# A ten-stage transformer kernel: the root of the norm on ScalarE, masks in one pass, own slots for one stage's modulation weights, and a new order at the stage passages

## The chip, the cores and the metric

The kernel runs on 1 core of one Trainium2 chip, as one launch. The metric is device time in microseconds. The core has a matrix engine (TensorE, PE), VectorE (DVE), ScalarE (ACT), GpSimd (POOL) and SyncE (SP), whose queue issues the weight loads here. Each engine runs its own instruction stream in order; they meet by semaphores.

## The reference

Two transformer blocks of depth 2 in float32 follow each other, on 256 tokens of 1024 channels. Cut to what the change touches:

```python
def rms_norm(x, g):
    return x * lax.rsqrt(jnp.mean(x * x, axis=-1, keepdims=True) + EPS) * g

def first_block(x, c, ...):          # layer 0: conv + fox attention, layer 1: nsa attention
    mods = einsum('bd,lde->lbe', silu(c), ada_w) + ada_b
    for layer in range(2):
        sh1, sc1, g1, sh2, sc2, g2 = jnp.split(mods[layer], 6, axis=-1)
        h = modulate(rms_norm(x, norm_g[layer, 0]), sh1, sc1)
        x = x + g1 * mixer(h)
        h = modulate(rms_norm(x, norm_g[layer, 1]), sh2, sc2)
        x = x + g2 * peer_ffn(h, ...)      # 16384 experts, all of them multiplied through
    return x

def second_block(x, ...):
    for i in range(2):
        x = x + 0.5 * swiglu(rms_norm_2(x, ffn1_norm[i]), ...)
        h = rms_norm_2(x, mix_norm[i])
        y_ssd, y_att = ssd_mixer(...), dilated_attention(q, k, v)   # 16 heads
        x = x + jnp.concatenate([y_ssd, y_att], axis=-1) @ w_out[i]
        x = x + 0.5 * swiglu(rms_norm_2(x, ffn2_norm[i]), ...)
    return x

def attention(...):                   # the form common to fox, nsa and the dilated one
    s = q @ k * scale (+ bias); s = where(mask, s, -inf)
    p = exp(s - max(s)); p = p / sum(p)
```

## The kernel before

The ten stages run one after the other in this order: mix0 (conv and fox attention), peer0, mix1 (nsa attention), peer1, ffnA0, ssd0, ffnB0, ffnA1, ssd1, ffnB1. X, 256 rows by 1024, stays on chip as two tiles of 128 rows (t = 0, 1).

**Weights.** Every weight comes in tiles of 128x1024 float32 (512 KB), in the order of the list `c.stream`. `sync_program` (L532) loads them on SP's queue into RING, which has five slots (`NR`); the load of tile n waits until tile n - 5 is used. ACT makes HI, a copy of the tile in PE's reduced float format (`hi_upto`, L510), and DVE, in places POOL, makes LOW, what is left of the tile (`lo_upto`, L523). PE multiplies three times: HI by the high half of the activations, HI by their low half, LOW by their high half. HI has four slots.

**Modulation.** `ada`, the weights of the modulation, has pieces of eight such tiles. They are spread as background work over the stages by `modulation_plan`: per piece a first step (POOL loads and clears an accumulator), eight slots (`modulation_vector`, L575: DVE multiplies a tile by a column of silu(c) and adds it up, no HI or LOW) and a last step (`modulation_tensor`: four matmuls of 512 columns, L604, or sixteen of one column, L610). The pieces 2, 3, 4 and 8 (`OWN`, L310) don't come through RING: they go to separate places in the arena of mix0 (nine) and mix1 (four), on the same SP queue, behind a given ring load (L539). The five pieces 6, 7, 9, 10, 5 belong to peer0: from its tile pv0 64 on, every loop has a step, and the 40 tiles go through RING, so that there the ring carries pu, pv and ada by turns. A loop of peer projects one pu tile (L820, L823) and multiplies one pv tile in (L2021).

**Attention.** `attention_vector` works through items (a head and 128 queries, 384 scores in PSUM): in fox 8, in mix1 32, in ssd0 and ssd1 16 each. DVE adds the mask to the scores (L1206; in ssd L1209 in two parts, with a scale) and writes them to SBUF, then takes the negated maxima of the first 128 and the last 256 columns (L1213, L1214). ACT exponentiates with the maximum as its bias (`exps`, L1156 or L1159). DVE inverts the sums (L1229) and, in nsa, applies the gate (L1233); in ssd it also multiplies by a multiplicity (L1225, one fused pass of multiply and sum). POOL scales the weights (L1252, L1253), PE turns them (L1062), ACT copies the turned ones (L1135), PE multiplies them by the values (L1076, L1079). PE's program interleaves these steps over two pairs of items and a slot of four output projections (L880).

**The stage passage.** The last two tiles of a stage go through `last_slots` (L847): matmuls into y's four quarters q = 2t + hf (row tile t, column half hf), then `residual_vector` on DVE adds each quarter to X (L927, or L933 and L936 where the modulation has a gate: mix and peer). `norm_squares` on ACT sums the squares of row tile 0 (L660) and of the halves of row tile 1 (L664), `norm_pool` on POOL makes the two reciprocal roots (L675 to L685), `norm_rows_vector` on DVE and L667 on ACT scale the rows (L692, L694), PE transposes them (`norm_tensor`, L722, eight for each row tile, with dummy transposes L702 ahead of and between them that keep PE busy), and ACT and DVE apply the norm's gain and modulation to the turned columns (`norm_scalar` L738, L740, L748; `norm_vector` L759, L761 for the high half, L770, L775 for the low half). The projection of the next stage begins (L788, L791 for two tiles, then L796 with the low halves).

Between the quarters 1 and 2 the DVE of the stage that ends runs `lo_upto` up to the second tile of the next stage:

```python
for t in range(2):
    if t and s != STAGES[-1]:
        lo_upto(dve, c, "dve", c.halved[c.turn[c.first_tile(STAGES[STAGES.index(s) + 1])] + 1])
    for hf in range(2):
        q = 2 * t + hf
```

## Time and profile before

| | us |
|---|---|
| three runs | 3279.09, 3284.2, 3280.8 |
| median | 3280.8 |
| profiled execution | 3282.07 |
| its span | 3280.2 |
| PE busy | 3183.9 (97%) |
| DVE busy | 2567.5 (78%) |
| ACT busy | 1675.3 (51%) |
| POOL busy | 479.8 (15%) |
| DMA | 177 GB/s mean, 581.97 MB |

The span is the profiler's, from first to last instruction; 1.87 us of the execution lie around it. The median belongs to the unprofiled runs. A row of the timeline reads: start in us, length in us, engine, line, operation, output and inputs, count; in brackets the idle of the engine ahead of it and what ended that idle. Where a line has several instructions in a row, the length is of all.

### The profile page before, as it was taken

How to read it: one execution, taken by the hardware profiler on the slowest of the kernel's cores; microseconds unless marked ns; L12 is line 12 of the kernel's file. 1: busy time of each engine (PE TensorE's matmuls, PEld its weight loads, DVE VectorE, ACT ScalarE, POOL GpSimd, SP SyncE). 2: the span in 40 equal slices, each digit the busy share in tenths (PEclk: the TensorE clock that was granted, in tenths of full speed). 3: DMA queues.
4: the chain of work that ended last, by engine and by line, in shares of the span. 5: the costliest groups of instructions: out<-in, count | busy, mean ns of one | idle time of the engine just before them, and what ended most of it. 6: DMA issues, size and time to landing. Idle time of an engine off the chain costs nothing.

```text
span 3280.2 us, 52817 instructions
## 1 busy us (share of the span) xinstructions
PE 3183.9 (97%) x20371; PEld 2743.3 (84%) x20371; DVE 2567.5 (78%) x4318; ACT 1675.3 (51%) x2679; POOL 479.8 (15%) x361
## 2 busy tenths in 40 slices
PE   6899999999999889999999999999999999999999
PEld 6789987888888669997788888889878888888787
DVE  7879999888877569999977667758777677687775
ACT  3454555444454464555554555446654444565543
POOL 1168100000000257600000000001140000022300
PEclk9999999999999899999999999999999999999999
DMA  9435445577766225545566555555335555544354
GB/s 333 165 125 181 148 162 172 187 263 239 261 212 237 84 66 168 168 147 169 171 206 221 186 192 174 189 173 173 122 123 186 187 180 189 174 143 139 124 191 167
DMA packets 160518, 581.97 MB, mean 177 GB/s; under 512 B 18448, under 2 KB 20240, under 8 KB 160144
## 3 DMA queue, kind: packets, MB, share of 16 engines
q1 hardware_dynamic: 156528, 569.69, 52.3%
q10 hardware_dynamic: 3168, 8.35, 0.7%
q8 instruction: 164, 2.69, 0.3%
q0 software_dynamic: 576, 0.57, 0.1%
q14 instruction: 82, 0.67, 0.1%
HBM read 576.96 MB, written 1.05 MB: 176 GB/s over the span
## 4 chain that ended last, share of the span: by engine, by line
PE 87%; DVE 8%; issue 2%; ACT 2%; DMA 1%; POOL 1%; ACTq 0%; DVEq 0%; POOLq 0%
PE P L2021 21%; PE P L820 16%; PE P L880 12%; PE P L1998 11%; PE P L823 8%; PE P L809 7%; PE P L1984 2%; DVE LOW L523 1%; DVE ssd_a L2828 1%; PE P L788 1%; PE P L847 1%; PE P L905 1%; DVE mix_a L575 1%; PE P L1076 1%; PE P L791 1%
## 5 line engine op out<-in xcount | busy, mean ns | idle before, releaser
L523 DVE TENSOR_TENSOR LOW<-RING,HI 128x1024 fp32r<-128x1024 f32 x884 | 1082.2, 1227 | 205.6 <-ACT HI L510 204.8
L510 ACT ACTIVATE HI<-RING 128x1024 fp32r<-128x1024 f32 x988 | 1037.1, 1052 | 373.7 <-DMA RING<-in_pu 106.3
L820 PE MATMUL P<-HT,HI 128*128 128x512 f32 x2368 | 593.6, 392 | 0.5 <-ACT HI L510 0.4
L820 PEld LDWEIGHTS P<-HT,HI 128*128 128x128 f32 x2368 | 433.0, 188 | 88.9 <-issue 3.7
L823 PEld LDWEIGHTS P<-HT,LOW 128*128 128x128 f32 x2368 | 323.0, 190 | 23.1
L823 PE MATMUL P<-HT,LOW 128*128 128x256 f32 x2368 | 330.2, 282 | 0.0
L1998 PE MATMUL P<-HT,HI 128*128 128x256 f32 x2048 | 282.2, 285 | 0.0
L523 POOL TENSOR_TENSOR LOW<-RING,HI 128x1024 fp32r<-128x1024 f32 x104 | 251.5, 2424 | 87.2 <-ACT HI L510 78.3
L1998 PEld LDWEIGHTS P<-HT,HI 128*128 128x128 f32 x2048 | 258.4, 191 | 0.1
L809 PE MATMUL P<-HT,HI 128*128 128x256 f32 x1792 | 245.7, 291 | 9.0 <-DVE ssd_a L2862 4.8
L809 PEld LDWEIGHTS P<-HT,HI 128*128 128x128 f32 x1792 | 227.6, 195 | 19.9 <-issue 7.9
L831 DVE TENSOR_REDUCE peer_a<-P 128x256 f32<-128x512 f32 x128 | 88.0, 688 | 93.4 <-PE P L823 93.4
L2304 DVE TENSOR_TENSOR peer_a<-peer_a 128x256 f32<-128x256 f32 x256 | 159.4, 623 | 1.0 <-ACT peer_a L2092 1.0
L675 POOL TENSOR_SCALAR STAT<-STAT 128x1 f32<-128x1 f32 x10 | 2.2, 222 | 1067.6 <-ACT HT L660 1067.6
L2021 PE MATMUL P<-LOW,peer_wh 128*128 128x512 f32 x512 | 150.2, 415 | 0.0
L1998 PE MATMUL P<-HT,LOW 128*128 128x256 f32 x1024 | 143.7, 283 | 0.0
L2095 ACT ACTIVATE peer_a<-P 128x256 f32<-128x256 f32 x128 | 49.1, 384 | 182.6 <-PE P L1998 182.6
L555 POOL MEMSET ACC<- 128x1024 f32 x10 | 9.5, 954 | 894.7 <-PE P L1984 559.0
L2021 PE MATMUL P<-HI,peer_wh 128*128 128x512 f32 x512 | 138.2, 392 | 1.6 <-ACT peer_wh L2104 1.6
L2021 PE MATMUL P<-HI,peer_wl 128*128 128x512 f32 x512 | 138.1, 392 | 0.0
L2021 PE MATMUL P<-HI,peer_wh_latex 128*128 128x512 f32 x496 | 133.4, 391 | 1.6 <-ACT HI L510 1.6
L809 PE MATMUL P<-HT,LOW 128*128 128x256 f32 x896 | 127.9, 286 | 7.0 <-DVE LOW L523 7.0
(436 smaller groups left out, 5329.6 us busy)
## 6 DMA issues: line engine op xcount, KB each, us to landing
RING<-in_pu SPq DMA_DIRECT2D x256, 512.0 KB, 3.3
RING<-in_pv SPq DMA_DIRECT2D x256, 512.0 KB, 3.3
RING<-in_ada SPq DMA_DIRECT2D x64, 512.0 KB, 4.4
...
```

The lines of the kernel that those rows point to most:

```text
L510: act.activation(c.his[i % NHL], c.raw[m % NR], ACT.Copy).then_inc(*c.hi.at(("hi", m)))
L523: eng.tensor_tensor(c.low[m % NR], c.raw[m % NR], c.his[i % NHL].bitcast(F32), ALU.subtract).then_inc(*sig.at(("lo", m)))
L809: m = pe.matmul(ps[:, 0:256], w[:, k * 128:k * 128 + 128], c.ht[h][:, k, :], start=i == 0 and k == 0, stop=i == 2 and k == 7)
L820: pe.matmul(ps, hi[:, k * 128:k * 128 + 128], c.both[:, :, k, :], start=k == 0, stop=False)
L823: m = pe.matmul(ps[:, 0:256], lo[:, k * 128:k * 128 + 128], c.ht[0][:, k, :], start=False, stop=k == 7)
L831: dve.tensor_reduce(dst, ps, AX.X, ALU.add).then_inc(*c.dve.at(event, ("free", name, j)))
L880: m = pe.matmul(c.y[q], lhs[1 if i == 1 else 0][:, t * 128:t * 128 + 128], (lo if i == 2 else hi)[:, hf * 512:hf * 512 + 512], start=i == ...
L1984: m = pe.matmul(f.gate_bank[:, 64 * t:64 * t + 64], f.is_row[g % 2][:, t // SIDE, :, t % SIDE], f.share[g % 2][q][:, t // SIDE, :, t % SID ...
L1998: m = pe.matmul(ps[:, 0:256], w[:, k * 128:k * 128 + 128], c.ht[h][:, k, :], start=i == 0 and k == 0, stop=i == 2 and k == 7)
L2021: m = pe.matmul(c.y[q], (f.wl(j) if i == 1 else f.wh(j))[:, t * 128:t * 128 + 128], (lo if i == 2 else hi)[:, hf * 512:hf * 512 + 512], st ...
L2095: act.activation(f.act_of(c, j), c.psum(f.u, j)[:, 0:256], ACT.Gelu_apprx_tanh).then_inc(*c.act.at((f.s, "gelu", j), ("free", f.u, j)))
L2304: dve.tensor_tensor(ge, ge, f.gate_of(j), ALU.mult).then_inc(*c.dve.at((s, "weighed", j)))
```

## The change

1. **Own slots.** `OWN` takes in the pieces 6, 7, 9, 10 and 5. Their 40 tiles leave RING and go to five places in peer0's arena, on SP's queue behind a ring load, with a wait for the slot's earlier use. The steps begin at pv0 67 instead of 64.
2. **One-pass masks.** The mask, the scale and the maximum become two fused DVE instructions per item (128 and 256 columns). The masks have the opposite sign and so have the scores; the fused one adds and takes the minimum, and the exponential gets a scale of -1. The signs are put into factors that exist (`gq`, `gain`, `headsel`, the copy of kc); in nsaq the table's addition becomes a three-operand one.
3. **The root on ACT.** POOL keeps only `part` (now L696 in the new file). ACT takes both square roots, DVE both reciprocals. A dummy square root ahead of the squares loads the table.
4. **Last slots by column half** in row tile 1.
5. **The low half behind the rows**: where the stage has a gate, `lo_upto` leaves the residual and comes in `norm_rows_vector`, for the first tile, and in `norm_vector`, for the second.

```diff
-OWN, OWN_SLOTS, OWN_LATE_SLOTS = (2, 3, 4, 8), 9, 4
+OWN = (2, 3, 4, 8, 6, 7, 9, 10, 5)
+OWN_PLACES = ((0, "mix0", 9, 20700), (24, "mix1", 4, XN), (32, "peer0", 5, 10752))
...
-    spread(todo, [(("pv0", j), 1) for j in range(64, 127)])
+    spread(todo, [(("pv0", j), 1) for j in range(67, 127)])
...
         for q in c.own_behind.get((name, j), []):
-            before = q - (OWN_LATE_SLOTS if q >= 24 else OWN_SLOTS)
-            if q == 24:
+            begin, s, slots, _, _ = c.own_place(q)
+            before = q - slots
+            if q == begin and s == "mix1":
                 sp.wait_ge(*c.by("mix1", "htl", 7))
-            if before >= 24 or 0 <= before and q < 24:
+            if q == begin and s == "peer0":
+                sp.wait_ge(*c.by("peer0", "weighed", 63))
+            if before >= begin:
                 sp.wait_ge(*c.by("slot", OWN[before // 8], before % 8))
...
+    act.activation(c.stat(170, 1), c.const("ones")[:, 0:1], ACT.Sqrt)
     wait_rows(act, c, s, 1)
     act.activation(junk[:, 0:1024], c.x[:, 0, :], ACT.Square, scale=1.0 / 32, accum_out=c.stat(176, 1)).then_inc(
         *c.act.at((s, "squares", 0)))
+    act.wait_ge(*c.by(s, "squares", 0))
+    act.activation(c.stat(182, 1), c.stat(176, 1), ACT.Sqrt, bias=c.const("eps")).then_inc(*c.act.at((s, "rms", 0)))
...
+    act.wait_ge(*c.by(s, "squares", 2))
+    act.wait_ge(*c.by(s, "part"))
+    act.activation(c.stat(183, 1), c.stat(178, 1), ACT.Sqrt, bias=c.stat(179, 1)).then_inc(*c.act.at((s, "rms", 1)))
...
     wait_rows(dve, c, s, 3)
+    dve.wait_ge(*c.by(s, "rms", 0))
+    dve.reciprocal(root(c, 0), c.stat(182, 1)).then_inc(*c.dve.at((s, "root", 0)))
     dve.wait_ge(*c.by(s, "root", 0))
     dve.tensor_scalar(xn[:, 0, :], c.x[:, 0, :], root(c, 0), None, ALU.mult).then_inc(*c.dve.at((s, "rows", 0)))
+    if s != STAGES[0]:
+        lo_upto(dve, c, "dve", c.halved[c.turn[c.first_tile(s)]])
+    dve.wait_ge(*c.by(s, "rms", 1))
+    dve.reciprocal(root(c, 1), c.stat(183, 1)).then_inc(*c.dve.at((s, "root", 1)))
     dve.wait_ge(*c.by(s, "root", 1))
...
-    run(0, [(i, 1, hf) for i in range(3) for hf in range(2)]).then_inc(*c.pe.at(("used", tiles[0][0])))
-    run(1, [(i, 1, hf) for hf in range(2) for i in range(3)])
+    for hf in range(2):
+        m = run(0, [(i, 1, hf) for i in range(3)])
+        if hf:
+            m.then_inc(*c.pe.at(("used", tiles[0][0])))
+        run(1, [(i, 1, hf) for i in range(3)])
...
-        if t and s != STAGES[-1]:
+        if t and gate is None and s != STAGES[-1]:
             lo_upto(dve, c, "dve", c.halved[c.turn[c.first_tile(STAGES[STAGES.index(s) + 1])] + 1])
...
-            if a.scale is None:
-                x = dve.tensor_tensor(s, c.psum(a.s, "scores", i)[:, 0:384], mask, ALU.add)
-            else:
...
-            dve.tensor_reduce(a.stat(c, i, 0, 1), s[:, 0:128], AX.X, ALU.max, negate=True)
-            dve.tensor_reduce(a.stat(c, i, 1, 1), s[:, 128:384], AX.X, ALU.max, negate=True).then_inc(
-                *c.dve.at((a.s, "maxima", i)))
+            for n, (lo, hi) in enumerate(((0, 128), (128, 384))):
+                x = dve.tensor_tensor_reduce(s[:, lo:hi], c.psum(a.s, "scores", i)[:, lo:hi], mask[:, lo:hi],
+                                             1.0 if a.scale is None else a.scale(i)[n], FAR, ALU.add, ALU.min,
+                                             a.stat(c, i, n, 1))
+            x.then_inc(*c.dve.at((a.s, "maxima", i), ("free", a.s, "scores", i)))
...
-        dve.tensor_tensor(tb, tb, f.causal.unsqueeze(1).broadcast_to([128, 2, 384]), ALU.add).then_inc(
-            *c.dve.at((s, "bias", j)))
+        dve.scalar_tensor_tensor(out=tb, in0=tb, scalar=-1.0, in1=f.causal.unsqueeze(1).broadcast_to([128, 2, 384]),
+                                 op0=ALU.mult, op1=ALU.add).then_inc(*c.dve.at((s, "bias", j)))
```

How the instructions stand now. SP's queue in the late loops of peer0, before, with ada in the ring:

```order
60 L532 DMA RING<-in_pu 128x1024
61 L532 DMA RING<-in_pv 128x1024
62 L532 DMA RING<-in_ada 128x1024
63 L532 DMA RING<-in_pu 128x1024
64 L532 DMA RING<-in_pv 128x1024
65 L532 DMA RING<-in_ada 128x1024
```

and in the changed kernel (L544 is the ring's line there, L554 that of the own slots, `peer_a` the arena):

```order
60 L544 DMA RING<-in_pv 128x1024
61 L544 DMA RING<-in_pu 128x1024
62 L554 DMA peer_a<-in_ada 128x1024
63 L544 DMA RING<-in_pv 128x1024
64 L544 DMA RING<-in_pu 128x1024
65 L554 DMA peer_a<-in_ada 128x1024
```

The ring carries pu and pv alone; each load of ada stands behind a pair of them as before and goes to the arena.

DVE in mix1's attention, two items from the mask on, before:

```order
1405 L1206 TENSOR_TENSOR mix_a<-P,mix_a 128x384
1406 L1213 TENSOR_REDUCE STAT<-mix_a 128x1
1407 L1214 TENSOR_REDUCE STAT<-mix_a 128x1
1408 L1206 TENSOR_TENSOR mix_a<-P,mix_a 128x384
1409 L1213 TENSOR_REDUCE STAT<-mix_a 128x1
1410 L1214 TENSOR_REDUCE STAT<-mix_a 128x1
```

and after (L1226 is the fused pass; each is followed by the read of its accumulator):

```order
1357 L1226 ISA mix_a,STAT<-P,mix_a 128x128
1358 L1226 ISA STAT 128x1
1359 L1226 ISA mix_a,STAT<-P,mix_a 128x256
1360 L1226 ISA STAT 128x1
1361 L1226 ISA mix_a,STAT<-P,mix_a 128x128
1362 L1226 ISA STAT 128x1
1363 L1226 ISA mix_a,STAT<-P,mix_a 128x256
1364 L1226 ISA STAT 128x1
```

Six instructions are eight now, of which four are reads of one value per partition.

DVE at the passage from peer0 to mix1, before (L523 is the LOW pass, L692 and L694 the rows, L761 the columns):

```order
1228 L936 TENSOR_TENSOR X<-X,peer_a 128x512
1229 L523 TENSOR_TENSOR LOW<-RING,HI 128x1024
1230 L933 TENSOR_TENSOR peer_a<-P,peer_a 128x512
1231 L936 TENSOR_TENSOR X<-X,peer_a 128x512
1232 L933 TENSOR_TENSOR peer_a<-P,peer_a 128x512
1233 L936 TENSOR_TENSOR X<-X,peer_a 128x512
1234 L692 TENSOR_SCALAR mix_a<-X,STAT 128x1024
1235 L694 TENSOR_SCALAR mix_a<-X,STAT 128x640
1236 L761 TENSOR_SCALAR HT<-P,MOD 128x256 x4
1237 L775 TENSOR_TENSOR HT<-mix_a,HT 128x256 x8
```

and after (L953 and L956 are the residual, L703 and L709 the reciprocals, L705 and L711 the rows, L778 and L792 the columns, L535 the LOW pass):

```order
1240 L956 TENSOR_TENSOR X<-X,peer_a 128x512
1241 L953 TENSOR_TENSOR peer_a<-P,peer_a 128x512
1242 L956 TENSOR_TENSOR X<-X,peer_a 128x512
1243 L953 TENSOR_TENSOR peer_a<-P,peer_a 128x512
1244 L956 TENSOR_TENSOR X<-X,peer_a 128x512
1245 L703 RECIPROCAL STAT<-STAT 128x1
1246 L705 TENSOR_SCALAR mix_a<-X,STAT 128x1024
1247 L709 RECIPROCAL STAT<-STAT 128x1
1248 L711 TENSOR_SCALAR mix_a<-X,STAT 128x640
1249 L778 TENSOR_SCALAR HT<-P,MOD 128x256 x4
1250 L535 TENSOR_TENSOR LOW<-RING,HI 128x1024
1251 L792 TENSOR_TENSOR HT<-mix_a,HT 128x256 x8
```

LOW moved from between the quarters to between the two passes over the columns. ACT ahead of ffnB1, before:

```order
2186 L1127 ACTIVATE ssd_h<-P 128x256
2187 L510 ACTIVATE HI<-RING 128x1024 x2
2188 L660 ACTIVATE HT,STAT<-X 128x1024
2189 L664 ACTIVATE HT,STAT<-X 128x512 x2
2190 L667 ACTIVATE ffnB_a<-X,STAT 128x384
```

and after (L674 is the dummy, L676 and L682 the squares, L679 and L686 the roots):

```order
2223 L1147 ACTIVATE ssd_h<-P 128x256
2224 L522 ACTIVATE HI<-RING 128x1024 x2
2225 L674 ACT_TABLE_LOAD
2226 L674 ACTIVATE STAT<-CST 128x1
2227 L676 ACTIVATE HT,STAT<-X 128x1024
2228 L679 ACTIVATE STAT<-STAT,CST 128x1
2229 L682 ACTIVATE HT,STAT<-X 128x512 x2
2230 L686 ACTIVATE STAT<-STAT 128x1
2231 L688 ACTIVATE ffnB_a<-X,STAT 128x384
```

The table load and the dummy stand behind the HI copies and ahead of the squares; the roots stand behind their squares.

## Rows read from the trace of the kernel before

**Rows 1.** The page: span, and each engine's busy time, share, instructions.

```profile
span 3280.2 us, 52817 instructions
...
PE 3183.9 (97%) x20371; PEld 2743.3 (84%) x20371; DVE 2567.5 (78%) x4318; ACT 1675.3 (51%) x2679; POOL 479.8 (15%) x361
```

**Rows 2.** Stretches: PE, PEld, DVE, ACT, POOL busy us; clock, DMA share, GB/s.

```profile
626.88:982.71 355.83, 353.70 (x1809) 299.69 (x1808) 286.69 (x357) 174.52 (x253) 6.54 (x10) 1.00 0.71 243
1653.28:1998.13 344.85, 344.85 (x1746) 292.94 (x1745) 249.07 (x321) 176.94 (x253) 0.78 (x2) 1.00 0.61 201
```

**Rows 3.** Groups of PE's instructions in peer0's loops, 626.88 to 982.71.

```profile
L610 PE MATMUL P<-CST,ACC 128*128 128x1 f32 x64 | 7.4, 245 | 0.0
```

**Rows 4.** Timeline in a loop of peer0: start, length, engine, line, [idle].

```profile
772.17 1.06 ACT L510 ACTIVATE HI<-RING 128x1024 fp32r<-128x1024 f32 x1 [2.66 <-DMA RING<-in_pv]
...
773.37 1.17 PE L2021 MATMUL P<-HI,peer_wh_latex 128*128 128x512 f32 x4 [1.01 <-ACT HI L510]
```

**Rows 5.** Busy time by stretch again: the attentions of mix1, ssd0 and ssd1.

```profile
1118.00:1206.00 88.00, 72.20 (x462) 46.74 (x461) 56.14 (x182) 55.13 (x180) 49.29 (x65) 0.90 0.12 39
2386.00:2452.00 66.00, 62.94 (x351) 46.41 (x350) 54.37 (x167) 37.16 (x73) 31.61 (x32) 1.00 0.35 115
3030.00:3074.00 44.00, 41.28 (x246) 29.40 (x245) 38.04 (x128) 25.41 (x53) 23.22 (x26) 1.00 0.34 111
```

**Rows 6.** PE's waits in 1118 to 1206: us in total, times, longest.

```profile
PE P L1062 <- POOL mix_a L1253: 5.6, 9, 0.8
PE P L1675 <- DVE STAT L1229: 2.7, 6, 0.5
...
PE P L1062 <- DVE mix_a L1206: 1.9, 1, 1.9
```

**Rows 7.** Timeline in mix1's attention: an item's masks and its exponential.

```profile
1142.80 0.56 DVE L1206 TENSOR_TENSOR mix_a<-P,mix_a 128x384 f32<-128x384 f32 x1
...
1144.04 0.40 ACT L1156 ACTIVATE mix_a<-mix_a,STAT 128x128 f32<-128x128 f32 x1
```

**Rows 8.** Groups by shape of DVE's instructions in ssd0's attention, 2386 to 2452.

```profile
L1209 DVE SCALAR_TENSOR_TENSOR ssd_a<-P,STAT,ssd_a 128x256 f32<-128x256 f32 x15 | 7.1, 476 | 0.0
L1225 DVE CUSTOM_DVE_ANT_0 ssd_a<-ssd_a 128x256 f32<-128x256 f32 x16 | 6.7, 422 | 0.0
...
L1225 DVE CUSTOM_DVE_ANT_0 ssd_a<-ssd_a 128x128 f32<-128x128 f32 x16 | 4.6, 287 | 4.7 <-ACT ssd_a L1159 4.7
...
L1229 DVE RECIPROCAL STAT<-STAT 128x2 f32<-128x2 f32 x16 | 2.7, 166 | 0.6
```

**Rows 9.** PE's waits in ssd0's attention, 2386 to 2452.

```profile
PE P L1076 <- DVE STAT L1214: 1.2, 1, 1.2
PE P L1062 <- POOL ssd_a L1253: 1.0, 1, 1.0
```

**Rows 10.** Timeline of the passage ffnB0 to ffnA1.

```profile
2641.24 1.06 ACT L660 ACTIVATE HT<-X 128x1024 fp32r<-128x1024 f32 x1 [1.21 <-DVE X L927]
...
2645.61 0.56 DVE L694 TENSOR_SCALAR ffnA_a<-X,STAT 128x640 f32<-128x640 f32 x1 [1.20 <-POOL STAT L685]
...
2646.22 1.09 PE L722 MATMUL P<-CST,ffnA_a 128*128 128x128 f32 x8 [0.27 <-DVE ffnA_a L694]
```

**Rows 11.** Timeline of the passage peer0 to mix1.

```profile
993.63 1.22 DVE L523 TENSOR_TENSOR LOW<-RING,HI 128x1024 fp32r<-128x1024 f32 x1
...
997.53 0.75 DVE L692 TENSOR_SCALAR mix_a<-X,STAT 128x1024 f32<-128x1024 f32 x1
...
1002.97 2.24 DVE L775 TENSOR_TENSOR HT<-mix_a,HT 128x256 fp32r<-128x256 f32 x5 [0.46 <-ACT mix_a L748]
```

**Rows 12.** Timeline of ACT: a table load in ssd1 and what follows.

```profile
2837.84 1.28 ACT L2651 ACT_TABLE_LOAD   x1
2839.14 0.20 ACT L2651 ACTIVATE STAT<-ssd_a 16x1 f32<-16x1 f32 x1
```

**Rows 13.** Timeline of the start of mix0.

```profile
11.48 1.21 DVE L694 TENSOR_SCALAR mix_a<-X,STAT 128x640 f32<-128x640 f32 x1 [0.82 <-POOL STAT L685]
```

More of the change, by code:

```diff
@@ L15 @@
 NEG = -1e30
+FAR = 3e38
 NR = 5
@@ L368, in __init__ @@
         self.ring = [signal(f"ring{n}_landed", 16) for n in range(NR)]
-        self.own_ring = [signal(f"own{n}_landed", 16) for n in range(OWN_SLOTS + OWN_LATE_SLOTS)]
+        self.own_ring = [signal(f"own{n}_landed", 16) for n in range(sum(place[2] for place in OWN_PLACES))]
         self.landed = {n: signal(n + "_landed", 16)
@@ L415, in __init__ @@
         self.own_behind = {}
-        for order, slots, begin in ((FOX_ORDER, OWN_SLOTS, 4), ([t for t, _ in stage_tiles("mix1")], OWN_LATE_SLOTS, 6)):
+        for (_, s, slots, _), begin in zip(OWN_PLACES, (4, 6, 6)):
+            order = [t for t, _ in stage_tiles(s)]
             uses = []
+            if s == "peer0":
+                order = order[order.index(("pu0", 64)):]
             for place, t in enumerate(order):
                 for what, p, k in self.background.get(t, []):
-                    if what == "slot":
+                    if what == "slot" and p in OWN:
                         free = uses[-slots] + 5 if len(uses) >= slots else begin
@@ L452, in packed, with own_place @@
         return self.at(s, base + at, n)
+    def own_place(self, n):
+        first = [n >= place[0] for place in OWN_PLACES].count(True) - 1
+        before = sum(place[2] for place in OWN_PLACES[:first])
+        return (*OWN_PLACES[first], before)
     def own_tile(self, n):
-        if n >= 24:
-            return self.at("mix1", XN + n % OWN_LATE_SLOTS * 1024, 1024)
-        return self.at("mix0", 20700 + n % OWN_SLOTS * 1024, 1024)
+        begin, s, slots, at, _ = self.own_place(n)
+        return self.at(s, at + (n - begin) % slots * 1024, 1024)
     def own_signal(self, n):
-        return self.own_ring[OWN_SLOTS + n % OWN_LATE_SLOTS if n >= 24 else n % OWN_SLOTS]
+        begin, _, slots, _, before = self.own_place(n)
+        return self.own_ring[before + (n - begin) % slots]
     def own_landing(self, n):
-        return self.own_signal(n).sem, 16 * ((n - 24) // OWN_LATE_SLOTS + 1 if n >= 24 else n // OWN_SLOTS + 1)
+        begin, _, slots, _, _ = self.own_place(n)
+        return self.own_signal(n).sem, 16 * ((n - begin) // slots + 1)
     def neghalf(self, n):
@@ L1204, in attention_vector @@
                 first(dve)
-            if a.scale is None:
-                x = dve.tensor_tensor(s, c.psum(a.s, "scores", i)[:, 0:384], mask, ALU.add)
-            else:
-                for n, (lo, hi) in enumerate(((0, 128), (128, 384))):
-                    x = dve.scalar_tensor_tensor(out=s[:, lo:hi], in0=c.psum(a.s, "scores", i)[:, lo:hi],
-                                                 scalar=a.scale(i)[n], in1=mask[:, lo:hi], op0=ALU.mult, op1=ALU.add)
-            x.then_inc(*c.dve.at((a.s, "masked", i), ("free", a.s, "scores", i)))
-            dve.wait_ge(*c.by(a.s, "masked", i))
-            dve.tensor_reduce(a.stat(c, i, 0, 1), s[:, 0:128], AX.X, ALU.max, negate=True)
-            dve.tensor_reduce(a.stat(c, i, 1, 1), s[:, 128:384], AX.X, ALU.max, negate=True).then_inc(
-                *c.dve.at((a.s, "maxima", i)))
+            for n, (lo, hi) in enumerate(((0, 128), (128, 384))):
[3 more added lines that the diff above has]
+            x.then_inc(*c.dve.at((a.s, "maxima", i), ("free", a.s, "scores", i)))
         if 2 * m in a.slots[0]:
```

34 lines of the change are left out of this document (12 added, 22 removed).

## The prediction

> **What bounds the kernel now.** I read the page first, then TensorE's busy time by stretch, then its waits in the stretches that have some, then the timeline around one example of each wait. The page [rows 1] has TensorE (PE) busy for 3183.9 of 3280.2 us, so only some 96 us of the span are open to a change that takes no matmul away; the work of VectorE (DVE), ScalarE (ACT) and GpSimd (POOL) counts only where PE waits for it. Where the change works these places are small: about 2.1 us of idle in peer0's long loop plus loops that are a little long [rows 2], 15.8 us in the attention of mix1 and 3.1 and 2.7 us in those of ssd0 and ssd1 [rows 5], and some tenths in each stage passage [rows 10]. The profiled execution took 3282.07 us, 1.87 us more than its span; the median of the three runs is 3280.8 us, 1.3 us less. I add up against 3282.07 and take 1.3 off at the end.
>
> **Own slots for peer0's ada tiles.** The two stretches of [rows 2] hold 62 loops of peer0 and the same 62 of peer1. peer0's take 355.83 us, peer1's 344.85, which is 10.98 us more. 64 matmuls of one column [rows 3], the sums of the modulation, exist in peer0's alone, with 7.4 us; the change moves them three loops later and keeps them. 3.6 us are left. Their cause is to be seen in one loop [rows 4]: ACT waits 2.66 us for a pv tile to land before it can make HI, and PE then waits 1.01 us for ACT. In these loops three tiles share the five ring slots (pu, pv, ada), so SP's loads run 1.7 loops ahead; afterwards there are two tiles in the ring, 2.5 loops ahead. The bytes stay the same. PE's idle there (355.83 - 353.70 = 2.1) is the lower end and 3.6 the upper; nothing added lies on PE. If a loop is bound by DVE instead, the gain is zero, but DVE is busy for 286.69 of 355.83 us, so it has room. I take **-3.0**. The 40 own loads go out on SP's queue right behind a ring load. Where a slot's wait is not met, all ring loads behind it stand still; that is a rival below.
>
> **One-pass masks.** Per item (one head, 128 queries, 384 keys) DVE now runs an addition over 384 columns and two maxima, in series: from the start of L1206 at 1142.80 to ACT's exponential at 1144.04 it is 1.24 us [rows 7]. The change leaves two fused passes (128 and 256 columns), each followed by a read of the accumulator. The nearest row is the same kind of instruction at L1225, with SBUF inputs: 0.287 and 0.422 us [rows 8]. From PSUM, L1209 takes 0.476 for 256 columns; so a fused pass would cost no more than about 0.35 + 0.48 = 0.83 us even with nothing overlapped, and 0.71 with SBUF's times. The exponentials come 0.41 to 0.53 us earlier; I take 0.45. Below nothing: a fused pass over PSUM could only lose if it took over 0.6 us per 128 columns, twice the row. The negation is free (a scale in instructions that exist), except that eight 128x768 additions of nsaq become three-operand ones on DVE, beside PE's work.
>
> What it is worth is decided by which wait of PE it ends [rows 6]. In mix1, six waits of the scores for DVE's L1229 (2.7 us) are in truth waits for the queue of exponentials ahead of ACT's copy; one 0.45 us shift removes them: -2.7. The one start of 1.9 us (the first turned weights) follows the same chain once and loses 0.45; the copies and the end give some 0.2. The nine waits for POOL's L1253 (5.6 us) stay: POOL begins earlier by the shift, but PE also arrives earlier by what it gained, and POOL's two multiplications are not shortened. mix1: **-3.3**, ends -1.5 (only half of the waits hang on the masks) and -5.
>
> In ssd0 the waits are 1.2 us for the maxima L1214 and 1.0 us for the weights L1253 [rows 9]; two items stand ahead of each. An item there has one pass more than in mix1 (the scaled addition goes in two pieces, the larger with 0.476 us, [rows 8]), so I estimate 0.55 us saved in each. The first wait goes wholly, half of the second, and the remaining 0.9 us stay: -1.7. ssd1's idle is 2.7 against 3.1 [rows 5], so the same: **-3.4** for both, ends -1 and -5. Fox's eight items I count at nothing.
>
> **Root on ACT, low half behind the rows, column halves.** In an ffn or ssd passage [rows 10] the order is: ACT squares (after an idle of 1.21 us before L660), POOL's root, rows on DVE (idle 1.20 us for POOL), PE's second eight transposes (idle 0.27). Added on ACT: a dummy Sqrt with its table load, 1.28 us [rows 12] plus 0.2, then two Sqrt of some 0.2 us; removed: four of POOL's five steps per stage. The load fills the idle before L660, here 1.21 us, in the other stages more; so squares start at most 0.3 us late, and they have that much room since rows wait for the fourth quarter of X anyway. On DVE a reciprocal comes ahead of rows 0 and of rows 1; that of 128x2 takes 0.166 us [rows 8]. Rows 0 come some 0.17 us later, rows 1 about 0.5 us earlier, and the eleven transposes that PE runs between them bound what that is worth: of the 0.27 us gap I count 0.2 as won, five times: **-1.0**, ends -1.4 and +0.9 (only the reciprocal counts, and nothing is won). The column halves make the third quarter of the product ready six matmuls earlier, but DVE is then still in the LOW pass that stands ahead of it, which the change leaves there when the stage has no gate: nothing.
>
> At peer0 to mix1 and peer1 to ffnA0 the LOW pass (L523, 1.22 us) stood between the second and third quarter and goes behind the rows [rows 11]. DVE is the chain there, so L692 comes at 997.53 - 1.22 + 0.17, 1.05 us earlier, and so do the transposes. But LOW then stands ahead of the residuals of the columns (L775, which now starts at 1002.97 after 0.46 us of waiting for ACT), and PE uses these at the end of the projection: they come only 0.46 us earlier. Lower end 0.45, upper 1.05 each; I take 0.6: **-1.2**. At mix0 to peer0 and mix1 to peer1 POOL makes the low halves, and nothing of that kind moves. The last stage's fourth quarter is unchanged.
>
> **The start.** DVE's rows 1 (L694) begin at 11.48 after 0.82 us for POOL's root, and a train of modulation passes follows [rows 13]. They come up to 0.6 us earlier, if the weights have landed, which at full DMA load is open: **-0.3**, ends 0 and -0.7.
>
> **Sum**: 3.0 + 3.3 + 3.4 + 1.0 + 1.2 + 0.3 = 12.2 us; 3282.07 - 12.2 = 3269.9, less 1.3: **3268.5 us**. With all upper ends it would be some 17 us, with all lower ends 4.
>
> **Rival 1: the masks lie off the path.** 9 of PE's waits in mix1 name POOL, with twice the time of those for L1229 [rows 6]. If POOL's two passes per item, not the exponentials, pace the loop, the earlier maxima only lengthen ACT's and DVE's idle. For it: the size of these waits. Against: POOL is busy for 49.29 of 88 us [rows 5] and so is not full. It leaves 5.5 us of gain: 3275.3. Chance 0.17.
>
> **Rival 2: the long loops of peer0 are not the ring's.** If the landings are late because three loads of 512 KB per loop share the DMA engines (busy 0.71 against 0.61 in peer1, [rows 2]), other slots change nothing. 3.0 us less gain: 3271.5. Chance 0.12.
>
> **Rival 3: the table load is longer than its row.** The trace shows 1.28 us and the next instruction of ACT 0.02 us behind it [rows 12]. If a switch held ACT for about as long again, squares at the passages with 1.2 us of idle would start some 1.7 us late, rows 0 0.8 us late: 0.8 + 0.2 in two passages, some 0.3 in three others, 3 us in all: 3271.5. Chance 0.04. The Trainium skill ("ScalarE: Activation LUTs", What ACT_TABLE_LOAD costs) has such a rule, which speaks against this change: a load of about 1283 ns and a drain of about 1380 ns for each switch to another set. The load agrees with the row; of a drain the row shows nothing, neither idle ahead of the load nor behind it.
>
> **Rival 4: SP's queue stands still (slower).** Each of the 40 own loads waits until DVE has used the tile five before it, and ring loads queue behind. DVE runs up to a loop behind PE. If the wait holds SP longer than the lead of the ring (2.5 loops of 355.83/62 = 5.7 us, less the landing and the conversion), HI comes late in that loop. It decides from 0.46 us per such loop on: then 40 x 0.46 = 18.5 us eat the other 9.2 us and end over 0.2% above before. At 0.6 us it would be 3280.8 - 9.2 + 24 = 3295.6. Against: five slots at one tile per 1.25 loops hold six loops of the stream, and DVE is at most one behind. Chance 0.04.
>
> **How the numbers follow.** About 0.2% (6.6 us) is what a measurement of this kernel can tell from no change: faster is below 3274.2, slower above 3287.4. The forecast's case, all terms within their ends, has 0.58 and reaches from 3263 to 3274; a rest of 0.05 is a change of the stretches in which PE gets its lower clock, either way by some us. Faster: nearly all of 0.58, 0.12 + 0.04, a third of rival 1, most of the upper rest: 0.80. Within: the rest of rival 1 and the forecast's weak tail: 0.15. Slower: 0.05. The range 3262 to 3276 takes in rivals 1 to 3.
>
> **What would show it.** Peer0's 62 loops 3 us shorter, and no wait of PE for HI in them. In mix1 the six waits for L1229 gone, those for L1253 as before; one fused pair at most 0.85 us. In ssd0 no wait for maxima. At ffnA1's passage no gap ahead of the second transposes, squares at most 0.3 us later. At peer0 to mix1 the first transposes 1 us earlier. SP never waiting long at an own slot. Wrong would be: ring waits as before, a mask pair over 1.1 us, ACT late at the squares by over 0.5 us, or half-clock stretches where there were none.

## The result, and the profile after

Beside the kernel before on one chip, the changed kernel took 3264.36 us (median of four, 3262.5 to 3270.88) against 3282.3 (four runs, 3279.09 to 3284.2), a ratio of 0.9952 with the interval 0.9938 to 0.9966: 11 to 20 us faster. The forecast was 3268.5, from 3262 to 3276. In two later comparisons the same code took 3262.2 and 3263.77 us; over its 15 runs the median is 3263.0. The profiled execution is the slowest of them, 3270.88 us for a span of 3269.1, which matters below.

The page after: span and engines. PE's work is what it was ([rows 1]), and the span is 11.1 us shorter:

```profile
span 3269.1 us, 52878 instructions
...
PE 3181.1 (97%) x20371; PEld 2745.3 (84%) x20371; DVE 2534.8 (78%) x4378; ACT 1697.2 (52%) x2720; POOL 462.2 (14%) x321
```

The same 62 loops of peer0 as in the first line of [rows 2], by stretch (PE, PEld, DVE, ACT, POOL, clock, DMA share, GB/s): 351.96 us against 355.83, PE has no idle left, and the DMA share is unchanged.

```profile
624.24:976.20 351.96, 351.96 (x1810) 300.10 (x1809) 287.06 (x357) 175.24 (x253) 6.51 (x10) 1.00 0.71 245
```

The three attentions between the same matmuls as in [rows 5] (462, 351 and 246 of them, as there). They take 82.6, 64.5 and 42.5 us where it was 88, 66 and 44: PE's idle falls from 15.8 to 12.8, from 3.1 to 1.6 and from 2.7 to 1.3 us, and in mix1's 2.4 us more go with PE's busy time at a granted clock of 0.94 for 0.90. DVE's busy time falls by a quarter in mix1's and by a sixth in the other two.

```profile
1114.26:1196.83 82.57, 69.75 (x462) 45.18 (x461) 41.15 (x214) 54.94 (x180) 48.83 (x65) 0.94 0.13 42
2379.02:2443.52 64.50, 62.90 (x351) 46.36 (x350) 45.26 (x165) 38.18 (x75) 31.89 (x32) 1.00 0.36 117
3020.70:3063.20 42.50, 41.25 (x246) 29.43 (x245) 31.32 (x128) 25.02 (x53) 23.14 (x24) 1.00 0.35 114
```

PE's waits in mix1's attention after (us, times, longest). The six waits for L1229 and the one for L1206 of [rows 6] are no longer listed; POOL's multiplications (L1267 now) have taken most of the latter over, 7.3 us for 5.6. In the second fence, those of ssd0: the one for the maxima of [rows 9] is gone, 1.2 us remain behind ACT's copy.

```profile
PE P L1082 <- POOL mix_a L1267: 7.3, 9, 1.7
PE P L1689 <- ACT mix_a L1155: 2.1, 6, 0.3
```

```profile
PE P L1096 <- ACT ssd_a L1155: 1.2, 2, 0.9
PE P L1082 <- POOL ssd_a L1267: 0.4, 1, 0.4
```

The fused pass itself, on the timeline of mix1's attention (start, length). From the start of one item's pair to the next it is 0.56 us, where three instructions took 1.12 in series; each read of the accumulator hides behind the next pass. Where ACT has nothing but the maxima to wait for, its exponential starts 0.68 us behind the first pass (1142.70 and 1143.38), where it was 1.24 ([rows 7]). By shape in ssd0, with a scale, the fused pass takes 478 ns for 256 columns, as L1209 did without the minimum ([rows 8], 476).

```profile
1138.65 0.29 DVE L1226 CUSTOM_DVE_ANT_0 mix_a<-P,mix_a 128x128 f32<-128x128 f32 x1
...
1138.87 0.08 DVE L1226 DVE_READ_ACCUMULATOR2_ANT STAT<- 128x1 f32 x1
1138.87 0.42 DVE L1226 CUSTOM_DVE_ANT_0 mix_a<-P,mix_a 128x256 f32<-128x256 f32 x1
...
1139.21 0.29 DVE L1226 CUSTOM_DVE_ANT_0 mix_a<-P,mix_a 128x128 f32<-128x128 f32 x1
...
1142.70 0.29 DVE L1226 CUSTOM_DVE_ANT_0 mix_a<-P,mix_a 128x128 f32<-128x128 f32 x1
...
1143.38 0.40 ACT L1176 ACTIVATE mix_a<-mix_a,STAT 128x128 f32<-128x128 f32 x1 [1.03 <-DVE STAT L1226]
```

```profile
L1226 DVE CUSTOM_DVE_ANT_0 ssd_a<-P,ssd_a,STAT 128x256 f32<-128x256 f32 x14 | 6.7, 478 | 0.0
```

The passage ffnB0 to ffnA1 after, against [rows 10]. The table load runs beside X's first two quarters (L947), and the squares start 0.2 us after their end; the root of tile 1 is on DVE at 2635.93 and the rows at 2636.13 wait for nothing. The second transposes (L739) now start right behind the three dummies (L719), 0.5 us after their rows are ready: the 0.27 us gap is gone.

```profile
2631.11 1.29 DVE L947 SCALAR_TENSOR_TENSOR X<-P,X 128x512 f32<-128x512 f32 x2 [1.60 <-PE P L864]
...
2631.20 1.28 ACT L674 ACT_TABLE_LOAD   x1
...
2632.61 1.04 ACT L676 ACTIVATE HT<-X 128x1024 fp32r<-128x1024 f32 x1
...
2635.93 0.16 DVE L709 RECIPROCAL STAT<-STAT 128x1 f32<-128x1 f32 x1
...
2636.13 0.55 DVE L711 TENSOR_SCALAR ffnA_a<-X,STAT 128x640 f32<-128x640 f32 x1
...
2636.88 0.49 PE L719 MATMUL P<-CST 128*128 128x128 f32 x3
...
2637.21 1.04 PE L739 MATMUL P<-CST,ffnA_a 128*128 128x128 f32 x8
```

The passage peer0 to mix1 after, against [rows 11]. LOW (L535) stands between the columns and the low halves (L792). Against the shift of 6.5 us that the program has ahead of this passage, the rows of tile 0 (L705) come 0.93 us earlier.

```profile
990.08 0.75 DVE L705 TENSOR_SCALAR mix_a<-X,STAT 128x1024 f32<-128x1024 f32 x1
...
994.66 1.22 DVE L535 TENSOR_TENSOR LOW<-RING,HI 128x1024 fp32r<-128x1024 f32 x1
...
995.80 2.57 DVE L792 TENSOR_TENSOR HT<-mix_a,HT 128x256 fp32r<-128x256 f32 x7
```

### The profile page after: what moved, and what is told of

Same layout as the page of the kernel before. It is cut to its first block, busy times and chain, and to the rows that moved or that the text cites. A ratio compares the mean times of both kernels' runs of the same rounds, so it can differ in the third digit from the quotient of the medians.

```text
span 3269.1 us, 52878 instructions
## 1 busy us (share of the span) xinstructions
PE 3181.1 (97%) x20371; PEld 2745.3 (84%) x20371; DVE 2534.8 (78%) x4378; ACT 1697.2 (52%) x2720; POOL 462.2 (14%) x321
## 3 DMA queue, kind: packets, MB, share of 16 engines
HBM read 576.96 MB, written 1.05 MB: 177 GB/s over the span
## 4 chain that ended last, share of the span: by engine, by line
PE 88%; DVE 7%; ACT 2%; issue 1%; DMA 1%; POOL 1%; ACTq 0%; DVEq 0%; POOLq 0%
PE P L2035 22%; PE P L837 17%; PE P L900 12%; PE P L2012 11%; PE P L840 9%; PE P L826 7%; PE P L1998 2%; DVE LOW L535 1%; DVE ssd_a L2842 1%; PE P L805 1%; PE P L864 1%; PE P L925 1%; PE P L1082 1%; PE P L808 1%; PE P L1096 1%
## 5 line engine op out<-in xcount | busy, mean ns | idle before, releaser
L535 DVE TENSOR_TENSOR LOW<-RING,HI 128x1024 fp32r<-128x1024 f32 x884 | 1081.6, 1226 | 172.0 <-ACT HI L522 170.9
L535 POOL TENSOR_TENSOR LOW<-RING,HI 128x1024 fp32r<-128x1024 f32 x104 | 252.1, 2430 | 90.4 <-ACT HI L522 90.0
L696 POOL TENSOR_SCALAR STAT<-STAT 128x1 f32<-128x1 f32 x10 | 4.7, 468 | 1065.3 <-DVE STAT L703 567.5
L2106 ACT ACTIVATE peer_a<-peer_a 128x256 f32<-128x256 f32 x128 | 53.3, 416 | 158.3 <-DVE peer_a L848 158.3
```

The lines of the kernel that those rows point to most:

```text
L535: eng.tensor_tensor(c.low[m % NR], c.raw[m % NR], c.his[i % NHL].bitcast(F32), ALU.subtract).then_inc(*sig.at(("lo", m)))
L2106: act.activation(f.act_of(c, j), f.act_of(c, j), ACT.Gelu_apprx_tanh).then_inc(*c.act.at((f.s, "gelu", j)))
```

## The experiments

To see where time goes I use, besides the times, one number from two traces: the start of a matmul of PE minus the start of the same matmul (same line, same place in the order) in the kernel before. It is called the shift. Its steps, in us, over the places of the program:

| stretch, by time in the kernel before | changed kernel, three traces | slots alone | masks alone | passage alone | root alone |
|---|---|---|---|---|---|
| the start, up to 92 | -0.6, -0.6, -1.0 | -0.2 | +0.1 | -0.7 | -0.9 |
| peer0's loops, 626 to 984 | -3.9, -3.9, -3.9 | -3.9 | -0.9 | -2.1 | -1.0 |
| passage peer0 to mix1 | -1.25, -1.25, -1.25 | 0.0 | 0.0 | -1.25 | -0.12 |
| mix1's first tiles, 1003 to 1022 | +1.4, +0.1, +1.5 | +1.0 | +1.4 | +1.0 | +0.4 |
| and on to 1040 | +1.2, +2.1, -0.2 | +1.6 | +1.0 | -0.4 | +0.1 |
| mix1's attention, 1122 to 1199 | -3.6, -3.6, -3.8 | +0.25 | -3.6 | 0.0 | -0.2 |
| passage peer1 to ffnA0 | -0.8, -0.8, -0.8 | 0.0 | 0.0 | -0.8 | -0.1 |
| five ffn and ssd passages, each | -0.25 to -0.33 | 0.0 | 0.0 | -0.25 to -0.33 | -0.25 to -0.31 |
| ssd0's attention | -1.5, -1.5, -1.5 | 0.0 | -1.5 | 0.0 | 0.0 |
| ssd1's attention | -1.5, -1.5, -1.5 | 0.0 | -1.5 | 0.0 | 0.0 |

(The first of the three traces is that of the result, the others those of all_parts and all_again.) In mix1's attention 3.2 us of the 3.6 are there by 1196, in steps of 0.52 us about 10.1 us apart; the rest stands where PE's granted clock is 0.50 in the kernel before (1198 to 1204). From 1022 to 1040 the mean clock is 0.91 in the kernel before, 0.82, 0.91 and 0.90 in the three traces of the changed one, 0.83 with the slots alone, 0.82 with the masks alone, 1.00 with the passage alone and 0.91 with the root alone, and the steps of that row follow it, except in all_parts, where a wait of 4.5 us for HI stands there too.

**The own slots alone.** Only `OWN`, `OWN_PLACES`, the later first step and what serves them:

```diff
-OWN, OWN_SLOTS, OWN_LATE_SLOTS = (2, 3, 4, 8), 9, 4
+OWN = (2, 3, 4, 8, 6, 7, 9, 10, 5)
+OWN_PLACES = ((0, "mix0", 9, 20700), (24, "mix1", 4, XN), (32, "peer0", 5, 10752))
```

> The kernel before with the own slots for peer0's ada tiles alone (and its steps three loops later). My theory: the landings that ACT waits for in peer0's late loops were late because three tiles shared five ring slots. Then the 62 loops shrink by 3.9 us as in the changed kernel (355.8 to about 351.9), nothing else moves, and the whole is 3.9 us less than before. Rival (landings are late because three loads a loop share the DMA engines): loops within 0.5 us of 355.8 and no time gained. Rival (the gain in the changed kernel came from the passage before it, which shifts the stage against the loads): the same, no gain here.

Measured: 3278.21 us (12 runs) against 3280.66 (25 runs), ratio 0.999 (0.9982 to 0.9999), 2.5 us by the medians and not 3.9. ACT's waits for landings in these loops, first in the kernel before, then here; PE's own waits for HI there, 2.0 us in four places, are gone. 129 us in 85 waits have become 20 in 30, at the same bytes:

```profile
ACT HI L510 <- DMA RING<-in_pu: 79.0, 40, 4.5
ACT HI L510 <- DMA RING<-in_pv: 50.1, 45, 2.7
```

```profile
ACT HI L521 <- DMA RING<-in_pv: 14.4, 20, 1.7
ACT HI L521 <- DMA RING<-in_pu: 5.3, 10, 1.7
```

The loops of peer0 by stretch, here and in two kernels without own slots (masks alone and passage alone):

```profile
626.35:978.31 351.96, 351.96 (x1810) 300.08 (x1809) 287.18 (x356) 175.94 (x253) 6.55 (x10) 1.00 0.70 245
```

```profile
625.65:980.58 354.93, 352.96 (x1809) 299.92 (x1808) 286.52 (x357) 174.91 (x253) 6.56 (x10) 1.00 0.69 243
```

```profile
623.51:977.25 353.74, 353.25 (x1810) 299.67 (x1809) 286.28 (x357) 175.01 (x253) 6.53 (x10) 1.00 0.70 244
```

With own slots the loops take 351.94 to 351.96 us in each of five traces, whatever else is in the kernel; without them 355.8, 354.9, 353.7 and, with the root alone, 354.9. So the ring was the cause, as the first theory says, and neither the DMA share nor the stage's shift. The edit also starts the steps three loops later, which no run separates from the slots. That nothing else moves isn't borne out: mix1's first tiles take 2.6 us back up to 1040, in part with a lower clock. And the price that the kernel before pays varies between 1.8 and 3.9 us from one trace to another, which agrees with 2.5 us of gain in time.

**The masks alone.** The fused passes and the signs:

```diff
-                x = dve.tensor_tensor(s, c.psum(a.s, "scores", i)[:, 0:384], mask, ALU.add)
...
-            dve.tensor_reduce(a.stat(c, i, 0, 1), s[:, 0:128], AX.X, ALU.max, negate=True)
...
+                x = dve.tensor_tensor_reduce(s[:, lo:hi], c.psum(a.s, "scores", i)[:, lo:hi], mask[:, lo:hi],
```

> The kernel before with the fused masks alone. My theory: all that the attentions gained is theirs: about 3.3 us in mix1 (0.52 us per 10.07 us period), 1.5 in ssd0, 1.2 in ssd1 and about 0.9 in fox, 6.9 us in all; 3275 us against 3282. Rival (the masks lie off the path behind POOL's two multiplications and what was gained came with the passages): under 2 us. PE's waits for L1253 of 5.6 us in mix1 stay, those for L1229 go.

Measured: 3273.69 us (8 runs), ratio 0.997 (0.9959 to 0.9981), 7 us by the medians. mix1's attention shifts by 3.6 us, the ssd ones by 1.5 each, with no passage edit in the kernel. The rival falls: the gain is there, though the waits for POOL stay. PE's waits in its mix1, where L1229 is no longer named:

```profile
PE P L1063 <- POOL mix_a L1248: 7.3, 9, 1.9
PE P L1670 <- ACT mix_a L1136: 2.4, 7, 0.3
```

**The three passage edits alone.**

```diff
+    act.activation(c.stat(170, 1), c.const("ones")[:, 0:1], ACT.Sqrt)
...
+    dve.reciprocal(root(c, 0), c.stat(182, 1)).then_inc(*c.dve.at((s, "root", 0)))
...
-        if t and s != STAGES[-1]:
+        if t and gate is None and s != STAGES[-1]:
```

> The kernel before with the three edits of the passage alone (root on ACT with its dummy, column halves, low half behind the rows). My theory: 1.2 us at the start, 1.25 at peer0 to mix1, 0.9 at peer1 to ffnA0, 0.28 in each of the five ffn and ssd passages; 4.8 us in all, of which up to 1.4 is given back in mix1, where PE then waits longer for a tile of nsac to land. So 3.4 to 4.8 us. Rival (a table load costs more than its 1.28 us): squares late and under 2 us gained.

Measured: 3277.06 us (12 runs), ratio 0.9987 (0.9978 to 0.9996), 3.6 us by the medians, over the rival's 2. The shifts at the passages are those expected, 1.4 us over the five ffn and ssd ones; the start has 0.7 for the 1.2 expected, and 1.0 us of the whole is given back at mix1's first tiles. But these cost 1.4 us with the masks alone too, and 1.0 with the slots alone, where the passage is as before: it is not the passage that is taken back there.

**The changed kernel beside them.**

> The changed kernel again, to have its time beside the parts on the same chip. If the parts work at different places and none covers another, their gains add up to this one's: 3.9 + 6.9 + 4 = 15 us, near the 15.8 us of the first comparison. Rival (parts share a wait): the sum of the parts differs from it by over 3 us.

Measured: 3262.2 us (6 runs), ratio 0.9936 (0.9923 to 0.9949), 18.5 us by the medians. The three parts together have 13.0, so by the medians 5.5 us are in no part, over the rival's 3. But the intervals of the three parts are 5.6, 7.2 and 5.9 us wide and this one's 8.5, and by the ratios the parts have 17.4 us and the whole 21.0. The times don't show that anything is missing, nor that nothing is. At the passages and in the attentions of mix1 and ssd the steps of the parts in the table add up to the changed kernel's to 0.3 us.

**The root alone**, without the low half behind the rows and without the column halves.

```diff
     wait_rows(dve, c, s, 3)
+    dve.wait_ge(*c.by(s, "rms", 0))
+    dve.reciprocal(root(c, 0), c.stat(182, 1)).then_inc(*c.dve.at((s, "root", 0)))
```

> The kernel before with the root on ACT alone. Theory: the five passages of the ffn and ssd kind gain 0.28 us each and the start 0.7; at peer0 to mix1 and peer1 to ffnA0 the LOW pass stays ahead, so that of the 1.25 us there at most 0.2 are left. 2 us in all. Rival: the root earns the 1.25 there as well, and all of passage_alone's 4 us is the root's.

Measured: 3276.86 us (10 runs, 3272.97 to 3287.48), ratio 0.9989 (0.9978 to 1.0). By the medians that is 5.0 us, more than the three edits together, with an interval from 0 to 7: the times can't tell theory from rival, and the shifts must. The ffn and ssd passages have their 0.25 to 0.31 us each from the root; at peer0 to mix1 and peer1 to ffnA0 it brings 0.1 us, so 1.1 of the 1.25 us and 0.7 of the 0.8 are not the root's.

**Without the column halves.**

```diff
-    for hf in range(2):
-        m = run(0, [(i, 1, hf) for i in range(3)])
...
+    run(0, [(i, 1, hf) for i in range(3) for hf in range(2)]).then_inc(*c.pe.at(("used", tiles[0][0])))
+    run(1, [(i, 1, hf) for hf in range(2) for i in range(3)])
```

> The changed kernel with the last slots of row tile 1 in their former order (no column halves). Theory: DVE, not the product's quarters, is late in every passage, so the transposes start where they do in the changed kernel, within 0.1 us, at all nine. Rival: the low half behind the rows made DVE free early enough for the third quarter to matter at peer0 to mix1 and peer1 to ffnA0: 0.3 to 0.7 us later there.

Measured: 3264.77 us (3 runs), ratio 0.9952 (0.9936 to 0.9969). Its shifts at the passages are the changed kernel's to 0.02 us, 1.26 at peer0 to mix1 among them. The column halves do nothing here, and what the root doesn't bring there is the low half's.

**Without the dummy root.**

```diff
-    act.activation(c.stat(170, 1), c.const("ones")[:, 0:1], ACT.Sqrt)
```

> The changed kernel without the dummy square root, so that the table load falls behind the first squares, on the way to the rows. If a load costs what its row says (1.28 us), the root of row tile 0 comes 1.28 us later, rows 0 wait for it and the second transposes start 0.9 to 1.3 us later in each of the nine passages but the first, about 8 to 11 us in all. If a switch held ACT for 2.7 us, it would be over 20 us. If the load has cover behind the squares too, under 2 us.

Measured: 3270.78 us (4 runs), ratio 0.9958 (0.9943 to 0.9973), nearly 8 us over the median of the changed kernel's 15 runs; by the ratios to the kernel before beside each it is 2 to 7 us, and the interval overlaps that of the first comparison (0.9938 to 0.9966). The trace has less: an ffn or ssd passage is 0.4 to 0.6 us longer than in the changed kernel, the two at peer0 and peer1 0.2, the start 1 us, in all 3.8. Whether the time holds more than the trace's 3.8 us isn't shown. ACT at ffnA1's passage:

```profile
2633.15 1.06 ACT L675 ACTIVATE HT<-X 128x1024 fp32r<-128x1024 f32 x1 [2.03 <-DVE X L946]
...
2634.32 1.28 ACT L678 ACT_TABLE_LOAD   x1
2635.61 0.30 ACT L678 ACTIVATE STAT<-STAT,CST 128x1 f32<-128x1 f32 x1
2635.81 0.61 ACT L681 ACTIVATE HT<-X 128x512 fp32r<-128x512 f32 x1
```

The load takes 1.28 us and the root follows 0.01 us behind it; nothing stands for a drain. It has cover in this place too, since the third and fourth quarter of X come late anyway, and this I had not seen when I expected 8 to 11 us: what the load adds to rows 0 is hidden up to X's fourth quarter.

**Two places for peer0's ada tiles.**

```diff
-OWN_PLACES = ((0, "mix0", 9, 20700), (24, "mix1", 4, XN), (32, "peer0", 5, 10752))
+OWN_PLACES = ((0, "mix0", 9, 20700), (24, "mix1", 4, XN), (32, "peer0", 2, 10752))
```

> The changed kernel with two places for peer0's ada tiles in its arena and not five. Each ada load now waits on SP's queue until DVE has used the tile two before it, close to the moment at which SP gets there. Theory of the prediction's rival 4: the wait then holds the ring loads behind it, HI comes late in 40 loops, and peer0's 62 loops grow by 0.5 us per such loop, 20 us. My theory: a wait of SP of up to a loop is within the lead of the ring (2.5 loops), so the loops grow by under 4 us.

Measured: 3265.15 us (4 runs), ratio 0.9955 (0.994 to 0.997). The loops are the same to 0.01 us:

```profile
621.76:973.72 351.96, 351.96 (x1810) 300.10 (x1809) 286.97 (x357) 175.83 (x253) 6.53 (x10) 1.00 0.71 245
```

But SP hardly waits at an own slot here, once in these loops and for 0.6 us, and in the changed kernel never:

```profile
SPq L554 <- DVE peer_a L2318: 0.6, 1, 0.6
```

So rival 4 falls because its wait doesn't come about, with five places or with two. What a wait of SP of up to a loop would cost is not shown.

**mix1's four ada loads two ring loads later.** In the result's trace PE waits at mix1's first tiles for one tile of nsac, issued at 1000.16 and converted from 1010.61 on.

```diff
-        for (_, s, slots, _), begin in zip(OWN_PLACES, (4, 6, 6)):
+        for (_, s, slots, _), begin in zip(OWN_PLACES, (4, 8, 6)):
```

> The changed kernel with mix1's four own ada loads two ring loads later on SP's queue. In mix1 a tile of nsac issued at 1000.16 lands only at 1010.6 and PE waits 1.93 us for it (0.53 before the change, which gave back 1.4 us). Theory: the four loads behind it and mix1's constants share the DMA engines with it; moved back, the tile lands earlier, and the wait falls to under 0.5 us. Rival: the constants that ACT's queue loads there hold it; the wait stays above 1.5 us.

Measured: 3268.3 us (5 runs), ratio 0.9953 (0.9939 to 0.9967), no gain. ACT's wait in the changed kernel, and in this one:

```profile
1010.61 1.06 ACT L522 ACTIVATE HI<-RING 128x1024 fp32r<-128x1024 f32 x1 [8.07 <-DMA RING<-in_nsac]
```

```profile
1010.09 1.06 ACT L522 ACTIVATE HI<-RING 128x1024 fp32r<-128x1024 f32 x1 [7.38 <-DMA RING<-in_nsac]
```

With the four loads behind it the tile lands 0.5 us earlier and PE waits 1.24 us for it where it was 1.93, which is neither the theory's 0.5 nor the rival's 1.5; the step of the shift over these tiles is 0.9 us, inside the 0.1 to 1.5 of the changed kernel's own traces. Further on PE waits again: 2.07 us for another tile of nsac (to 1019.87) and 0.84 for LOW in the changed kernel, 3.51 us for LOW behind a tile of nsaq here:

```profile
1022.70 1.40 PE L826 MATMUL P<-HT,LOW 128*128 128x256 f32 x8 [3.51 <-DVE LOW L535]
```

The sum is 4.8 us in both. So the four loads are not the main thing that holds it: the wait went to another tile. Whether mix1's constants on ACT's queue do it was not tried.

**Without the middle dummies.**

```diff
-        if t and s != STAGES[0]:
-            keep_clock(pe, c, ("clock", s, 1), 3)
```

> The changed kernel without the three dummy transposes between the two row tiles. In its trace the rows of tile 1 are ready 0.5 us before the second transposes start at ffnA1, which the dummies hold. My theory: PE's order is the bound there now, and the second transposes come 0.3 us earlier in nine passages, 2.5 us in all. Rival: the columns behind them, on DVE, are the bound, and nothing comes of it. Rival: PE's lower clock comes more often without the dummies: slower.

Measured: 3260.0 us (5 runs), ratio 0.9931 (0.9918 to 0.9945). In its trace five passages (the two behind peer0 and peer1, and those into ssd0, ffnA1 and ssd1) are 0.3 us shorter than the changed kernel's, as the sixteen transposes (L737) run through; the two from ssd to ffnB gain 0.05 us only:

```profile
2626.10 1.94 PE L737 MATMUL P<-CST,ffnA_a 128*128 128x128 f32 x16 [0.37 <-DVE ffnA_a L705]
```

The two were then put side by side:

> The changed kernel once more, beside the version without the middle dummies. Expected at 3262 us, 0.6% under the kernel before.

> The version without the middle dummy transposes again, on the same chip as the changed kernel. If its second transposes come 0.3 us earlier in nine passages and the half-clock stretch ahead of mix1's attention is short as in its first trace, it lies 3 to 5 us under all_again. If that stretch was a matter of the single execution, 2 to 3 us.

Measured: 3263.77 us (5 runs, ratio 0.9946, 0.9933 to 0.996) for the changed kernel and 3263.21 us (5 runs, ratio 0.9949, 0.9936 to 0.9963) without the dummies. In the times they can't be told apart, where 2 to 5 us were expected, though the passages of the trace are shorter again. So it is not shown that this version beats the changed kernel.

The two traces of all_again and of the result are of the same code and differ by 6.2 us (3264.72 and 3270.88). The stretch from ahead of mix1's attention to its end, between the same two matmuls, in the kernel before, in the changed one and in all_again:

```profile
1085.99:1217.02 131.03, 109.76 (x699) 78.56 (x699) 82.77 (x240) 71.34 (x209) 57.81 (x75) 0.90 0.20 61
```

```profile
1080.88:1209.70 128.82, 109.84 (x699) 79.47 (x699) 68.62 (x274) 73.26 (x213) 56.34 (x71) 0.89 0.19 62
```

```profile
1080.05:1203.40 123.35, 104.02 (x699) 74.47 (x699) 68.48 (x274) 73.25 (x213) 56.46 (x71) 0.94 0.20 65
```

The three have 699 matmuls each. At a mean clock of 0.89 some 28 us of the stretch ran at 1.2 GHz (twice 0.11 of 128.82), at 0.94 some 15 us. PE is busy for 5.8 us less with the same matmuls, which is all of the 5.5 us between these two executions of one code. The same in fox's end, 152 to 195 of the kernel before, and its counterpart in the changed one:

```profile
152.00:195.00 43.00, 39.12 (x239) 31.46 (x238) 29.59 (x55) 21.99 (x53) 20.50 (x19) 0.92 0.26 83
```

```profile
152.79:192.21 39.42, 35.85 (x239) 28.66 (x238) 27.33 (x58) 23.07 (x54) 16.54 (x14) 1.00 0.27 91
```

Of these 3.6 us, a wait of 1.27 us behind POOL's L1253 that became one of 0.47 explains 0.8:

```profile
PE P L1062 <- POOL mix_a L1253: 1.3, 1, 1.3
```

```profile
PE P L1082 <- DVE STAT L1226: 0.5, 1, 0.5
```

The rest goes with the clock, 0.92 against 1.00. With the root alone this stretch keeps 43.1 us and 0.92; with the masks alone it has 40.8 and 0.96, with all passage edits alone 40.2 and 1.00. The changed kernel itself has 40.7 and 0.96 in all_again, so the clock there is a matter of the single execution too.

## Why the prediction was right

**Sign and size.** 12.2 us were forecast (off 3280.8 that is 3268.6, not 3268.5, and the upper ends add up to 17.8, the lower to 4.6). The first comparison gives 0.9952, 15.8 us with 12.2 inside its interval, the medians 17 to 18.5 us in the three comparisons. The middle is larger than forecast in each. The range held it, near its lower end, and faster had 0.8. That the end of the range was needed is down to terms that were too small, and to 2 to 4.5 us that none of the steps accounts for.

**Own slots: right in the cause.** 3.0 us with the ends 2.1 and 3.6; 3.9 in the trace, a little over the upper end, 2.5 by the times of this part alone, and between 1.8 and 3.9 against the various traces without it. Of the 3.9, 2.1 are the idle that was read and the rest is in PE's busy time.

**Masks in mix1: right in sum.** 3.3 forecast, 3.6 measured alone and with the rest, 3.2 of it ahead of the low clock at its end. The waits for L1229 went, those for POOL stayed, as the step said; the one start of 1.9 us now stands under POOL's name with 1.7, so it lost 0.2 and not 0.45. The pair costs 0.56 us, well under the 0.83 that was its bound.

**ssd0 and ssd1: right, a little smaller**, 3.0 for 3.4.

**Fox: missed.** I counted its eight items at nothing, without a row. A wait of 1.27 us stood there and lost 0.8 us, and 2 to 3 us more went with the clock in the same stretch.

**The ffn and ssd passages: right in the mechanism, undersized**, 1.4 for 1.0: the reciprocal ahead of rows 0 costs the transposes 0.2 us, and yet the second ones come 0.27 us earlier or more, because nothing but the dummies stands between.

**peer0 to mix1 and peer1 to ffnA0: the size was wrong.** 0.6 us each were taken; 1.25 and 0.8 were measured, at peer0 to mix1 above the upper end of 1.05. The step that failed is the one that let the low halves bound the projection. They do start later relative to the passage (L792 at 995.80, 0.65 us earlier against that stage's shift, while the two sets of transposes are 0.93 and 1.19 earlier and the projection 1.25), but the eight passes then take 2.95 us for 3.54 and end 1.24 us earlier, so PE lost nothing. The rest of the miss stands between the first and the second transposes, whose rows start at 991.16, 1.6 us earlier against the same shift, with the root of tile 1 on ACT; the sum counted the LOW pass and the reciprocal alone. No run has the low half behind the rows without the root. The row [rows 11] showed DVE's wait, not PE's, and I had read no wait of PE there.

**The column halves: right**, nothing. **The start: open in size**, 0.3 forecast; 0.6 to 1.0 us in the five traces of the table with the root on ACT and 0.2 in those of no_halves and no_middle, which have it too; without it the start is 0.2 us earlier or 0.1 later.

**Not foreseen**: waits for landings at mix1's first tiles, which take 0.1 to 1.5 us back up to 1022 and, together with the clock, 1.4 to 2.7 up to 1040.

**The rivals.** Rival 1 is refuted by masks_alone, rival 2 by slots_alone, rival 3 by the rows of the table load in no_dummy. There a rule of the Trainium skill ("ScalarE: Activation LUTs", What ACT_TABLE_LOAD costs) bore on it, a drain of about 1380 ns with each switch: by that rule the root would have followed 1.4 us later, and it follows at once. Rival 4 never had its wait: SP didn't stand still at any own slot of peer0's loops, and for 0.6 us in all with two places.

**What stays open.** The parts alone add up to 13.0 us by their medians, the whole gives 16 to 18.5, and the intervals are too wide to call that a difference. The steps of the shift in the first trace are 0.6 (start), 0.8 (fox's wait), 3.9, 1.25, 3.6, 0.8, 1.4 and 3.0, less 1.4 at mix1's first tiles: 13.95 us. The other steps between the traces lie in stretches where PE's clock is low in one of them and not in the other, or between 1022 and 1040, and go both ways. That a kernel with fewer gaps gets fewer low stretches would follow from fox's stretch, but the record speaks against it: the mean granted clock is 0.991 over the changed kernel's 15 runs and 0.991 over the 35 of the kernel before beside 11 of them.
